# Hybrid trunk layer: squared rstd, a tap on ScalarE, earlier weights, later preparation of x

## The chip, the cores and the metric

The kernel runs on one core of a Trainium2 chip. The metric is the device time of one execution in microseconds (us); for the kernel before it is 1525.38 us, the median of 3 runs (1524.72 to 1525.91).

## The reference

One layer with a depth of 1, for 4096 prompt rows and 32 sample rows of 1024 channels:

```python
hn = rms_norm(x, norm_g)
proj = jnp.einsum('btd,de->bte', hn, w_in)
h_a, b_a, c_a, z_a, a_b, g_b, z_b = jnp.split(proj, SPLITS, axis=-1)     # 7 x 512
conv_a, new_a = causal_dwconv(hist_a, c_a * h_a, conv_a_w)               # 3 taps
out_a = b_a * conv_a * jax.nn.silu(z_a)
v_b = a_b * jax.nn.sigmoid(g_b)
conv_b, new_b = causal_dwconv(hist_b, v_b, conv_b_w)                     # 31 taps
s_b = jax.nn.silu(layer_norm(conv_b + conv_b_bias, ln_b_g, ln_b_b))
out_b = s_b * jax.nn.silu(z_b)
y = x + jnp.concatenate([out_a, out_b], axis=-1) @ w_out
```

A last RMSNorm follows. The rsqrt factor of a row, rstd, is one number for each token; since the product with W_in is linear, it can be multiplied in behind the matmul. For `c_a * h_a` that means rstd twice, so rstd squared.

## The kernel before

The tokens stand in 9 blocks of 460 columns, channels on the partitions. The blocks go by in five units of two blocks (the last has one). A unit has 14 periods, written (n) here, in the order ga0 zz0 hc0 ga1 bz0 hc1 bz1 ga2 zz1 hc2 ga3 bz2 hc3 bz3; each period makes two of the seven sections of W_in, a quarter (128 channels) of each. ga gives v, the input of the 31-tap convolution; hc gives u, the input of the 3-tap one; bz gives the gate of group A; zz that of group B. All products are in fp32 made of three passes with a high and a low part (lines L2344, L2345, L2346).

**Unit 0** (periods 0 to 13) multiplies x as it stands: four tiles (n,0) to (n,3) of 24 matmuls each in a period. Its weights come during the period before: SP loads them (`load_w`), ScalarE casts the high part (`weight_high`, L1502), VectorE takes the low part (`weights_low`, L1895), GpSimd makes sums of them (`weight_sums`, L1195 to L1200, and `sums_low`, L1206), and SP writes both to DRAM for the later units (`store_weights`, `store_sums`). The period's chunks reuse the place of those of two periods before, so their cast waits for that store. Tile (n,0) waits for the first half of `weights_low(n)`. A tile also waits until the PSUM bank that it takes is emptied: tile (n,3) needs the tile six before it, and what empties that one is `v1` or `u1` (L1986) or `scale_tile` (L1889), on VectorE. There a tile is scaled by rstd when it is emptied; hc tiles get the second factor by an extra multiplication `r` of a pair of 908 columns (L1979).

**Units 1 to 3** (periods 14 to 55) use seven Strassen products of 12 matmuls, in the order P1 P5 P6 P2 P7 P3 P4. The sums of x and their low parts (`form_sum`, `form_low`, L1904 to L1923) are made on VectorE from the scaled x of the unit, in the period before a unit starts and in its first (n = 14, 28, 42). Two 1840-column instructions there make the low parts of P3 and P4. Unit 4 and the output phase follow.

**What sets the order.** Every engine's program is written out by hand, in order, and waits on semaphores. On VectorE the 31 taps of each of the convolutions (`tap`, L2085) fill the periods; `tap_quota(n)` says how many each period takes. `finish(n-1)` makes v, u, the taps of the 3-tap convolution (`conv_a`, first tap t0 at L2026, t1 and t2 at L2029) or the gate of group A (`gate_a`, L2066). SP writes the gated group A out (`spill`, L896), and ScalarE may copy a new product into that buffer (`sets`, L1564) when that has landed. In the periods of one unit `prepare_x` loads the rows and columns of x for the next, takes their rstd and scales them (GpSimd, `x_scale`, L1173). GpSimd also forms the output weights (`out_form_step`, L1320, L1323), at one step a period from n = 15 on.

Of the kernel before, what the change touches and what calls it, by code (L numbers as in the profile page):

```python
# [25 lines left out]
TOK = BLOCKS * TB  # L26
STAT_COLS = 4
# [68 lines left out]
def dve_ops(n):  # L96
    taps = ["t0", "t1", "t2"]
    if unit(n) == 0:
        return {"ga": ["v1s", "v1", "v2"], "hc": ["r", "u1s", "u1", "u2"] + taps,
                "bz": ["b1s", "b1", "b2", "zs", "z"], "zz": []}[kind(n)]  # L100
# [59 lines left out]
def tap_quota(n):  # L160
# [5 lines left out]
    if g == G14 - 1 and u < 3:  # L166
        return 1
    if u == 0:
        return 9 if n % 2 else 8
    if g == 0 and u < 4:  # L170
        return 3
    return 11 if u < 4 else 12
# [41 lines left out]
RSTD_MOVES = 6  # L214
# [5 lines left out]
FORM_PERIODS = len(OUT_FORMS) + 1  # L220

# [7 lines left out]
def form_step(n):  # L229

    e, j = divmod(n - II - 1, FORM_PERIODS)
# [7 lines left out]
def build_program(nc, A):  # L239
    ctx = ExitStack()  # L240
    with ctx:
# [99 lines left out]

        def wait_first_rstd(eng, n, blocks=range(2)):
# [105 lines left out]
        first_rstd_made = sem("first_rstd_made")  # L448
        first_rstd_moved = sem("first_rstd_moved")
        first_w_in = [sem(f"first_w_in_{x}") for x in range(4)]  # L450
# [177 lines left out]

        def stat_count(w, b):
# [115 lines left out]
        def _(sp):  # L745
# [14 lines left out]
            def load_st(w, x, h):  # L760
                if w == 1:
# [3 lines left out]
                    if x == 3 and h == 1:  # L765
# [3 lines left out]
                        sp.wait_ge(dve_made, DVE_AT[RSTD_MOVES - 1, "r"])  # L769
# [18 lines left out]
            def prepare_x(n, early):  # L788
                w, g = unit(n) + 1, n % G14
# [233 lines left out]
            store_weights(1)  # L1023
            store_sums(1)

            for n in range(1, II):
# [4 lines left out]
                if n + 2 < II:  # L1031
                    load_w(n + 2)
# [7 lines left out]
            for n in range(II, III):  # L1040
# [3 lines left out]
                for i in range(7):  # L1044
# [4 lines left out]
                    if i == (6 if n % G14 == 0 else 4):  # L1049
# [69 lines left out]
        def _(pool):  # L1119
# [55 lines left out]
            def prepare_x(n):  # L1175
                w, g = unit(n) + 1, n % G14
# [184 lines left out]
            first_gate_times_rstd(0)  # L1361
            sums_low(1)
            weight_sums(2)
            first_gate_times_rstd(1)
            edges(0)
            sums_low(2)
# [69 lines left out]
        def _(act):  # L1436
# [46 lines left out]
            def squares_of_rows(n):  # L1483
                w, g = unit(n) + 1, n % G14
# [3 lines left out]
            def gains(n):  # L1488
                w, g = unit(n) + 1, n % G14
# [55 lines left out]
            def evacuate(n, t):  # L1545
# [3 lines left out]
                if unit(n) == 0:  # L1549
                    if kind(n) != "hc":  # L1550
# [8 lines left out]
                               FUNC[kind(n)]).then_inc(act_made, 1)  # L1559

# [279 lines left out]
        def _(dve):  # L1840
# [782 lines left out]
```

## Time and profile before

| | |
|---|---|
| median of 3 runs | 1525.38 us |
| profiled execution, its own time | 1527.43 us |
| its span, from the first to the last instruction | 1525.6 us |
| TensorE busy | 1506.6 us, 99% |
| VectorE busy | 1325.2 us, 87% |
| ScalarE busy | 588.8 us, 39% |
| GpSimd busy | 658.0 us, 43% |
| granted TensorE clock, mean | 0.996 of full speed |

The span is 1.83 us shorter than the profiled execution's own time, and that execution is 2.05 us above the median. Matmul records overlap: a matmul of 460 columns is shown with some 0.37 us while the next one starts 0.21 us behind it, so the distance between starts tells more than the busy share. PEclk is the granted clock of a stretch: 1.00 is 2.4 GHz and 0.50 is 1.2 GHz.

### The profile page before, as it was taken

The page shows a single profiled execution, that of the slowest core. Times are in us where ns is not written, and L with a number is a line of the kernel's source. Part 1 is how long each engine was busy: PE and PEld are TensorE (multiplying, and loading weights), DVE is VectorE, ACT ScalarE, POOL GpSimd, SP SyncE. Part 2 cuts the span into 40 slices and gives each one's busy share as a digit, 9 for nine tenths or more (in the row PEclk, how much of TensorE's full clock was granted, in tenths as well). Part 3 has the DMA queues.
Part 4 walks back from the last instruction along what each step waited for, and adds up shares of the span by engine and source line. Part 5 has one row for each costly group of instructions (what it writes and reads, how often), then busy time and mean ns, then how long its engine had stood idle before and what let it go on. Part 6 is the DMA issues. An engine that isn't in the chain of part 4 may idle for free.

```text
span 1525.6 us, 19727 instructions
## 1 busy us (share of the span) xinstructions
PE 1506.6 (99%) x7114; PEld 1326.9 (87%) x7114; DVE 1325.2 (87%) x1339; ACT 588.8 (39%) x981; POOL 658.0 (43%) x569
## 2 busy tenths in 40 slices
PE   9999999999999999999999999999999999999998
PEld 8889999988888888888888888888888778888886
DVE  7899999999998899879899894798799788888875
ACT  7543342433342343333253322224444344444433
POOL 4777869312423341243432241116654444444441
PEclk9999999999999999999999999999999999999999
DMA  6798787789998889899878977766877754555541
GB/s 248 291 352 322 278 309 264 273 295 333 313 325 268 271 274 352 299 327 290 276 251 281 314 244 233 240 221 204 243 223 222 257 179 170 177 191 180 179 152 69
DMA packets 119416, 388.75 MB, mean 255 GB/s; under 512 B 17804, under 2 KB 23052, under 8 KB 115736
## 3 DMA queue, kind: packets, MB, share of 16 engines
q1 hardware_dynamic: 116776, 387.36, 74.8%
q8 instruction: 57, 0.93, 0.2%
q10 hardware_dynamic: 2544, 0.14, 0.1%
q14 instruction: 39, 0.32, 0.1%
HBM read 278.98 MB, written 108.47 MB: 254 GB/s over the span
## 4 chain that ended last, share of the span: by engine, by line
PE 92%; DVE 5%; issue 1%; DMA 1%; POOL 1%; ACT 0%; POOLq 0%; DVEq 0%; ACTq 0%
PE ps L2344 30%; PE ps L2346 30%; PE ps L2345 30%; DVE ps L2085 1%; PE ps L2466 0%; DMA outa_spill<-sets 0%; PE ps L2459 0%; DVE xf L1923 0%; PE ps L2479 0%; DMA conv_b<-conv_spill 0%; DVE conv_a_acc L2029 0%; PE ps L2550 0%; PE ps L2554 0%; DVE conv_b L2125 0%; DVE w_ring L1895 0%
## 5 line engine op out<-in xcount | busy, mean ns | idle before, releaser
L2085 DVE SCALAR_TENSOR_TENSOR ps<-v,conv_b_taps,ps 128x920 f32<-128x920 f32 (+2 forms) x580 | 630.6, 1087 | 17.4
L2344 PE MATMUL ps<-xf,w_ring 128*128 128x460 f32 (+1 forms) x1624 | 603.9, 372 | 4.2 <-ACT sets L1564 2.6
L2346 PE MATMUL ps<-xf,w_ring 128*128 128x460 f32 (+1 forms) x1624 | 603.3, 371 | 0.0
L2345 PE MATMUL ps<-xf,w_ring 128*128 128x460 f32 (+1 forms) x1624 | 601.5, 370 | 0.0
L2344 PEld LDWEIGHTS ps<-xf,w_ring 128*128 128x128 f32 x1624 | 305.8, 188 | 39.4 <-ACT sets L1564 3.7
L2345 PEld LDWEIGHTS ps<-xf,w_ring 128*128 128x128 f32 x1624 | 305.8, 188 | 34.0
L2346 PEld LDWEIGHTS ps<-xf,w_ring 128*128 128x128 f32 x1624 | 305.3, 188 | 34.3
L1564 ACT ACTIVATE sets<-ps 128x460 f32<-128x460 f32 x168 | 92.6, 552 | 476.7 <-PE ps L2346 457.2
L1323 POOL TENSOR_TENSOR w_ring<-w_ring_f,w_ring 128x512 fp32r<-128x512 f32 x28 | 39.8, 1422 | 217.1 <-ACT w_ring L1594 217.1
L2344 PE MATMUL ps<-out_forms,w_ring 128*128 128x512 f32 x288 | 114.6, 398 | 2.5 <-DVE h_rows_odd L2273 2.0
L2346 PE MATMUL ps<-out_forms,w_ring 128*128 128x512 f32 x288 | 112.9, 392 | 0.0
L2345 PE MATMUL ps<-out_forms,w_ring 128*128 128x512 f32 x288 | 112.8, 392 | 0.0
L1274 POOL TENSOR_TENSOR sets<-sets 128x460 f32<-128x460 f32 x42 | 55.2, 1315 | 123.1 <-ACT sets L1564 123.1
L1214 POOL TENSOR_TENSOR w_ring<-w_ring_f,w_ring 128x512 fp32r<-128x512 f32 x56 | 75.1, 1352 | 67.7 <-ACT w_ring L1508 67.5
L2344 PE MATMUL ps<-xf 128*128 128x448 f32 (+1 forms) x224 | 84.1, 375 | 3.3 <-DVE v L1986 3.3
L1173 POOL TENSOR_TENSOR x_raw<-x_raw,rstd_spread 128x460 f32<-128x460 f32 x56 | 70.8, 1298 | 32.0 <-DMA rstd_spread<-rstd_spill 32.0
L2346 PE MATMUL ps<-xf 128*128 128x448 f32 (+1 forms) x224 | 83.2, 371 | 0.0
L2345 PE MATMUL ps<-xf 128*128 128x448 f32 (+1 forms) x224 | 82.9, 370 | 0.0
L2344 PEld LDWEIGHTS ps<-out_forms,w_ring 128*128 128x128 f32 x288 | 54.4, 189 | 14.2 <-DVE w_ring L2148 2.4
L2346 PEld LDWEIGHTS ps<-out_forms,w_ring 128*128 128x128 f32 x288 | 54.5, 189 | 12.0
L2273 DVE TENSOR_TENSOR h_rows_odd<-ps,h_rows_odd 128x512 f32<-128x512 f32 x56 | 38.4, 686 | 30.2 <-PE ps L2346 30.2
L2345 PEld LDWEIGHTS ps<-out_forms,w_ring 128*128 128x128 f32 x288 | 54.6, 190 | 11.1
(231 smaller groups left out, 2137.6 us busy)
## 6 DMA issues: line engine op xcount, KB each, us to landing
w_ring<-weight_forms SPq DMA_DIRECT2D x294, 512.0 KB, 5.4
weight_forms<-xf SPq DMA_DIRECT2D x7, 2048.0 KB, 11.5
weight_forms<-w_ring SPq DMA_DIRECT2D x7, 2048.0 KB, 10.4
out_weight_forms<-w_ring SPq DMA_DIRECT2D x28, 512.0 KB, 6.7
w_ring_f<-in_w_in SPq DMA_DIRECT2D x56, 256.0 KB, 3.6
x_raw<-in_xT SPq DMA_DIRECT2D x31, 460.0 KB, 7.0
xf_f<-in_w_in SPq DMA_DIRECT2D x24, 512.0 KB, 6.9
x_row<-in_x_prompt SPq DMA_DIRECT2D x24, 512.0 KB
```

The lines of the kernel that those rows point to most:

```text
L1173: pool.tensor_tensor(part, part, spread[:, 0:TB], ALU.mult).then_inc(x_scaled, 1)
L1214: pool.tensor_tensor(ring[:, slot, 1, :], ring_f32[:, slot, 1, :], ring[:, slot, 0, :].bitcast(F32), ALU.subtract).then_inc(late_lo, 1)
L1274: pool.tensor_tensor(sets[:, s, QC, :], sets[:, s, QC, :], sets[:, s, QD, :], ALU.add).then_inc(c22_made, 1)
L1323: pool.tensor_tensor(low, of, high, ALU.subtract).then_inc(wr_lo, 1)
L1564: act.activation(sets[:, n % 2, quarter, :], ps[:, bank, 0:TB], ACT.Copy).then_inc(copied, 1)
L2085: dve.scalar_tensor_tensor(dst, window, wb[:, j, k:k + 1], part, ALU.mult, ALU.add).then_inc(taps_done, 1)
L2273: dve.tensor_tensor(to, ps[:, bank_of_product(m, i), :], to, ALU.add).then_inc(h_add, 1)
L2344: pe.matmul(out, ahi, bhi, start=(start and x == 0), stop=False, skip_group_check=goes_on)
L2345: pe.matmul(out, ahi, blo, start=False, stop=False, skip_group_check=goes_on)
L2346: mm = pe.matmul(out, alo, bhi, start=False, stop=(stop and x == len(terms) - 1), skip_group_check=goes_on)
```

## The change

The multiplication `r` of the hc tiles in periods 2 and 5 goes away: their B-side tiles are scaled by rstd squared, which ScalarE makes once (`square_first_rstd`), and the plain rstd moves to that place at n = 6. The first tap t0 of unit 0's 3-tap convolution goes to ScalarE (`first_tap_of_conv_a`). The weights of period 3 are loaded, cast and split sooner. `tap_quota` gives periods 2 and 3 fewer taps. `x_step` puts unit 0's preparation of x a period later. `spill(n - 1)` stands at the same place in every period of units 1 to 3, and at a unit's start `finish` stands ahead of P4's low part. The output weights' steps start four periods later.

The diff, cut:

```diff
 def dve_ops(n):
     if unit(n) == 0:
-        return {"ga": ["v1s", "v1", "v2"], "hc": ["r", "u1s", "u1", "u2"] + taps,
+        factor = [] if n < RSTD_MOVES else ["r"]
+        return {"ga": ["v1s", "v1", "v2"], "hc": factor + ["u1s", "u1", "u2"] + taps[1:],
...
 def tap_quota(n):
...
+    if n < 4:
+        return 4 if n == 2 else 6
     if u == 0:
         return 9 if n % 2 else 8
     if g == 0 and u < 4:
         return 3
-    return 11 if u < 4 else 12
+    return (12 if g in (5, 9) else 11) if u < 4 else 12
...
+FORM_START = II + 5
 def form_step(n):
-    e, j = divmod(n - II - 1, FORM_PERIODS)
+    e, j = divmod(n - FORM_START, FORM_PERIODS)
...
+        def x_step(n):
+            return n % G14 - (1 if unit(n) == 0 else 0)
...
             def prepare_x(n, early):
-                w, g = unit(n) + 1, n % G14
+                w, g = unit(n) + 1, x_step(n)
...
             store_weights(1)
+            load_w(3)
             store_sums(1)
...
-                if n + 2 < II:
+                if 3 < n + 2 < II:
                     load_w(n + 2)
...
-                    if i == (6 if n % G14 == 0 else 4):
+                    if i == 4:
                         spill(n - 1)
...
             first_gate_times_rstd(0)
+            weight_sums(2)
             sums_low(1)
-            weight_sums(2)
+            sums_low(2)
             first_gate_times_rstd(1)
             edges(0)
-            sums_low(2)
...
-            def move_first_rstd():
+            def square_first_rstd():
                 act.wait_ge(first_rstd_made, 2)
                 act.wait_ge(w_sum, 8)
                 act.wait_ge(w_lo_w, 4)
+                act.activation(first_rstd_squared(), first_rstd(0), ACT.Square).then_inc(first_rstd_squares, 1)
+
+            def move_first_rstd():
+                act.wait_ge(first_scaled, SCALED_AT[RSTD_MOVES - 1, "B"])
                 act.activation(first_rstd(RSTD_MOVES), first_rstd(0), ACT.Copy).then_inc(first_rstd_moved, 1)
...
+            def first_tap_of_conv_a(n):
+                j, w = which(n), CA_W[0]
+                act.wait_ge(const_in, 112)
+                act.wait_ge(dve_made, DVE_AT[n, "u2"])
+                act.wait_ge(pool_made, POOL_AT[n, "zero"])
+                if j:
+                    act.wait_ge(dve_made, DVE_AT[period_of("bz", 0, j - 1), "z"])
+                act.activation(ca[:, 0:w], u[:, 0:w], ACT.Copy, scale=wa[:, j, 0:1]).then_inc(first_conv_a, 1)
...
             weight_high(2, 3)
+            weight_high(3, 0)
+            weight_high(3, 1)
             evacuate(0, 2)
             for t in range(4):
                 evacuate(1, t)
-            move_first_rstd()
+            square_first_rstd()
...
+                if n == RSTD_MOVES:
+                    move_first_rstd()
...
-                else:
+                elif n > 2:
                     weight_high(n + 1, 0)
                     weight_high(n + 1, 1)
                 evacuate(n, 0)
+                if kind(n - 1) == "hc":
+                    first_tap_of_conv_a(n - 1)
                 evacuate(n, 1)
...
             def scale_tile(n, t):
+                squared = kind(n) == "hc" and n < RSTD_MOVES
                 wait_tile(dve, n, t)
-                wait_first_rstd(dve, n, [t // 2])
+                if squared:
+                    dve.wait_ge(first_rstd_squares, 1)
+                else:
+                    wait_first_rstd(dve, n, [t // 2])
...
                         scale_tile(1, 3)
+                        weights_low(3)
                     first_tile_made(n, "B")
...
                 if uu == 0:
-                    after(n, "u2")
-                    dve.wait_ge(pool_made, POOL_AT[n, "zero"])
-                elif uu == 4:
+                    dve.wait_ge(first_conv_a, j + 1)
+                    for k in range(1, KA):
...
                 scale_tile(n, 0)
-                if n < II - 1:
+                if 2 < n < II - 1:
                     weights_low(n + 1)
                 finish(n - 1)
...
                     form_low(unit(n), P3)
+                    finish(n - 1)
                     form_low(unit(n), P4)
-                    finish(n - 1)
                     taps(TAPS_BEFORE[n])
```

The places in the engines' order. VectorE in periods 1 to 3, before; `w_ring<-xf_f` is the low part of period 3's weights, `sets<-sets,x_raw` is `r`, `u<-` and `v<-` empty tiles:

```order
L1889 TENSOR_TENSOR sets<-ps,x_raw 128x460 x3
L1997 TENSOR_TENSOR v<-ps,sets 128x460
L2082 TENSOR_SCALAR ps<-v,conv_b_taps,conv_b_bias_sb 128x938
L2085 SCALAR_TENSOR_TENSOR ps<-v,conv_b_taps,ps 128x938 x3
L1889 TENSOR_TENSOR sets<-ps,x_raw 128x448
L1895 TENSOR_TENSOR w_ring<-xf_f,w_ring 128x2x512 x2
L2085 SCALAR_TENSOR_TENSOR ps<-v,conv_b_taps,ps 128x938 x2
L1889 TENSOR_TENSOR sets<-ps,x_raw 128x460
L2085 SCALAR_TENSOR_TENSOR ps<-v,conv_b_taps,ps 128x938 x6
L1979 TENSOR_TENSOR sets<-sets,x_raw 128x908
L1984 TENSOR_TENSOR u<-ps,sets 128x32
```

The same place after:

```order
L1926 TENSOR_TENSOR sets<-ps,x_raw 128x460 x3
L1932 TENSOR_TENSOR w_ring<-xf_f,w_ring 128x2x512 x2
L2037 TENSOR_TENSOR v<-ps,sets 128x460
L2127 TENSOR_SCALAR ps<-v,conv_b_taps,conv_b_bias_sb 128x938
L2130 SCALAR_TENSOR_TENSOR ps<-v,conv_b_taps,ps 128x938 x3
L1926 TENSOR_TENSOR sets<-ps,w_ring_f 128x448
L1926 TENSOR_TENSOR sets<-ps,w_ring_f 128x460
L2130 SCALAR_TENSOR_TENSOR ps<-v,conv_b_taps,ps 128x938 x4
L2023 TENSOR_TENSOR u<-ps,sets 128x32
```

The low part stands ahead of v's second half and all taps; four taps and `r` are gone.

VectorE from there to the second job's v, at the end of period 3, before; `xf<-xf_f,xf` is the low part of period 4's weights:

```order
L1997 TENSOR_TENSOR u<-ps,sets 128x460
L1889 TENSOR_TENSOR sets<-ps,x_raw 128x448
L1895 TENSOR_TENSOR xf<-xf_f,xf 128x2x512 x2
L2026 TENSOR_SCALAR conv_a_acc<-u,conv_a_taps 128x910
L2029 SCALAR_TENSOR_TENSOR conv_a_acc<-u,conv_a_taps,conv_a_acc 128x910 x2
L2085 SCALAR_TENSOR_TENSOR ps<-v,conv_b_taps,ps 128x938 x2
L1889 TENSOR_TENSOR sets<-ps,x_raw 128x460
L2085 SCALAR_TENSOR_TENSOR ps<-v,conv_b_taps,ps 128x938 x7
L1984 TENSOR_TENSOR v<-ps,sets 128x32
L1986 TENSOR_TENSOR v<-ps,sets 128x416
```

The same place after:

```order
L2037 TENSOR_TENSOR u<-ps,sets 128x460
L1926 TENSOR_TENSOR sets<-ps,x_raw 128x448
L1932 TENSOR_TENSOR xf<-xf_f,xf 128x2x512 x2
L2059 SCALAR_TENSOR_TENSOR conv_a_acc<-u,conv_a_taps,conv_a_acc 128x910 x2
L2130 SCALAR_TENSOR_TENSOR ps<-v,conv_b_taps,ps 128x938
L1926 TENSOR_TENSOR sets<-ps,x_raw 128x460
L2130 SCALAR_TENSOR_TENSOR ps<-v,conv_b_taps,ps 128x938 x5
L2023 TENSOR_TENSOR v<-ps,sets 128x32
L2025 TENSOR_TENSOR v<-ps,sets 128x416
```

The first tap of the 3-tap convolution is gone from this engine, and three taps of the long one.

VectorE at the start of unit 3 (n = 42), before; the 1840-column rows are `form_low` (`xf`) and `form_sum` (`x_raw`), and `sets<-conv_a_acc,sets` is `gate_a` of the period before:

```order
L1923 TENSOR_TENSOR xf<-x_raw,xf 128x1840
L1916 TENSOR_TENSOR x_raw<-x_raw 128x1840
L1923 TENSOR_TENSOR xf<-x_raw,xf 128x1840 x2
L2066 TENSOR_TENSOR sets<-conv_a_acc,sets 128x920
L2085 SCALAR_TENSOR_TENSOR ps<-v,conv_b_taps,ps 128x920 x3
```

The same place after:

```order
L1960 TENSOR_TENSOR xf<-x_raw,xf 128x1840
L1953 TENSOR_TENSOR x_raw<-x_raw 128x1840
L1960 TENSOR_TENSOR xf<-x_raw,xf 128x1840
L2111 TENSOR_TENSOR sets<-conv_a_acc,sets 128x920
L1960 TENSOR_TENSOR xf<-x_raw,xf 128x1840
L2130 SCALAR_TENSOR_TENSOR ps<-v,conv_b_taps,ps 128x920 x3
```

`gate_a` stands between the low parts of P3 and P4, where it stood behind both.

## Rows read from the trace of the kernel before

**Rows 1.** The page: span, and busy time, share and instructions of each engine.

```profile
span 1525.6 us, 19727 instructions
PE 1506.6 (99%) x7114; PEld 1326.9 (87%) x7114; DVE 1325.2 (87%) x1339; ACT 588.8 (39%) x981; POOL 658.0 (43%) x569
```

**Rows 2.** Waits of TensorE: us in total, times, longest us.

```profile
PE ps L2344 <- DVE v L1986: 3.3, 1, 3.3
...
PE ps L2344 <- DVE w_ring L1895: 1.2, 1, 1.2
```

**Rows 3.** Stretches of unit 0: us, PE busy (x), PEclk, DMA share, GB/s.

```profile
69.30:75.61 6.31, 5.14 (x26) 1.00 0.96 323
75.61:80.50 4.89, 4.89 (x26) 1.00 0.98 363
...
105.23:115.36 10.13, 6.81 (x26) 0.83 0.76 290
```

**Rows 4.** The same view at two unit starts.

```profile
559.63:562.14 2.51, 2.51 (x13) 1.00 0.92 339
562.14:565.55 3.41, 2.78 (x14) 1.00 0.92 279
799.09:818.84 19.75, 17.34 (x74) 0.91 0.83 269
```

**Rows 5.** Timeline, VectorE, unit 0: start, us, line, operation [idle before <- releaser].

```profile
43.11 2.36 DVE L1895 TENSOR_TENSOR xf<-xf_f,xf 128x1024 fp32r<-128x1024 f32 x2 [2.32 <-ACT xf L1502]
...
52.08 0.63 DVE L1857 TENSOR_TENSOR conv_b_out<-x_raw,ps 128x460 f32<-128x460 f32 x1
...
69.33 3.44 DVE L1895 TENSOR_TENSOR w_ring<-xf_f,w_ring 128x1024 fp32r<-128x1024 f32 x2
...
82.85 1.10 DVE L1979 TENSOR_TENSOR sets<-sets,x_raw 128x908 f32<-128x908 f32 x1
...
85.66 3.96 DVE L1895 TENSOR_TENSOR xf<-xf_f,xf 128x1024 fp32r<-128x1024 f32 x2
89.54 1.72 DVE L2026 TENSOR_SCALAR conv_a_acc<-u,conv_a_taps 128x910 f32<-128x910 f32 x1
91.30 5.32 DVE L2029 SCALAR_TENSOR_TENSOR conv_a_acc<-u,conv_a_taps,conv_a_acc 128x910 f32<-128x910 f32 x2
...
99.42 8.60 DVE L2085 SCALAR_TENSOR_TENSOR ps<-v,conv_b_taps,ps 128x938 f32<-128x938 f32 x7
...
108.03 0.58 DVE L1986 TENSOR_TENSOR v<-ps,sets 128x416 f32<-128x416 f32 x1
```

**Rows 6.** Timeline, the other engines in unit 0's first periods.

```profile
45.12 5.39 POOL L1206 TENSOR_TENSOR w_ring<-w_ring_f,w_ring 128x1024 fp32r<-128x1024 f32 x2 [2.48 <-ACT w_ring L1502]
...
50.53 0.32 SPq L823 DMA_DIRECT2D weight_forms<-w_ring  x1
...
53.59 0.93 PE L2473 MATMUL ps<-conv_b_out,ones 128*128 128x460 f32 x2
...
64.95 0.95 ACT L1468 ACTIVATE w_ring_f<-x_raw 128x920 f32<-128x920 f32 x1
```

**Rows 7.** Timeline around the start of unit 3.

```profile
760.66 1.12 DVE L2066 TENSOR_TENSOR sets<-conv_a_acc,sets 128x920 f32<-128x920 f32 x1
...
797.14 5.14 DVE L1923 TENSOR_TENSOR xf<-x_raw,xf 128x1840 fp32r<-128x1840 f32 x2
...
804.42 0.32 SPq L896 DMA_DIRECT2D outa_spill<-sets  x1
...
811.47 0.55 ACT L1564 ACTIVATE sets<-ps 128x460 f32<-128x460 f32 x1 [10.39 <-DMA outa_spill<-sets]
```

**Rows 8.** Timeline, GpSimd and VectorE at the end of unit 0.

```profile
253.86 4.61 POOL L1173 TENSOR_TENSOR x_raw<-x_raw,rstd_spread 128x460 f32<-128x460 f32 x4
...
268.57 4.77 POOL L1206 TENSOR_TENSOR w_ring<-w_ring_f,w_ring 128x1024 fp32r<-128x1024 f32 x2
...
276.10 2.06 DVE L1904 TENSOR_TENSOR xf_f<-x_raw 128x1840 f32<-128x1840 f32 x1
```

More of the change, by code:

```diff
@@ L26 @@
 TOK = BLOCKS * TB
+RSTD_MOVES = 6
 STAT_COLS = 4
@@ L213 @@
 FIRST_BANKS, SUM_BANKS = [7, 5], [6, 5]
-RSTD_MOVES = 6
 OUT_FORMS = [P1, P2, P3, P5, P7, P6, P4]
@@ L340, in first_rstd, with first_rstd_squared @@
             return ring_f32[:, RSTD_SLOT, :, :].rearrange("p l m -> p (l m)")[:, 0:2 * TB]
+        def first_rstd_squared():
+            return ring_f32[:, RSTD_SLOT, :, :].rearrange("p l m -> p (l m)")[:, 0:2 * TB]
         def wait_first_rstd(eng, n, blocks=range(2)):
@@ L448, in build_program @@
         first_rstd_made = sem("first_rstd_made")
+        first_rstd_squares = sem("first_rstd_squared")
         first_rstd_moved = sem("first_rstd_moved")
+        first_conv_a = sem("first_conv_a_tap_0")
         first_w_in = [sem(f"first_w_in_{x}") for x in range(4)]
@@ L768, in load_st @@
                         sp.wait_ge(pool_made, POOL_AT[RSTD_MOVES - 2, "r"])
-                        sp.wait_ge(dve_made, DVE_AT[RSTD_MOVES - 1, "r"])
                 else:
@@ L1175, in prepare_x @@
             def prepare_x(n):
-                w, g = unit(n) + 1, n % G14
+                w, g = unit(n) + 1, x_step(n)
                 if w > 4:
@@ L1483, in squares_of_rows @@
             def squares_of_rows(n):
-                w, g = unit(n) + 1, n % G14
+                w, g = unit(n) + 1, x_step(n)
                 if w <= 4 and 1 <= g <= 4 * blocks_of(w):
@@ L1488, in gains @@
             def gains(n):
-                w, g = unit(n) + 1, n % G14
+                w, g = unit(n) + 1, x_step(n)
                 if w <= 4 and 2 <= g < 2 + 4 * blocks_of(w):
@@ L1882, in scale_tile @@
             def scale_tile(n, t):
+                squared = kind(n) == "hc" and n < RSTD_MOVES
                 wait_tile(dve, n, t)
-                wait_first_rstd(dve, n, [t // 2])
+                if squared:
+                    dve.wait_ge(first_rstd_squares, 1)
+                else:
+                    wait_first_rstd(dve, n, [t // 2])
                 (wait_a_free, wait_d_free, wait_b_free, wait_c_free)[t](dve, n)
                 cols = tile_cols(n, t)
-                rows = first_rstd(n)[:, TB * (t // 2):TB * (t // 2 + 1)]
+                rows = (first_rstd_squared() if squared else first_rstd(n))[:, TB * (t // 2):TB * (t // 2 + 1)]
                 dve.tensor_tensor(sets[:, n % 2, QUARTER[TILE_QUARTER[t]], cols], ps[:, bank_of(n, t), cols], rows[:, cols],
@@ L1964, in first_tile_made @@
                     dve.wait_ge(pool_made, POOL_AT[n, "r"])
+                elif unit(n) == 0 and n < RSTD_MOVES:
+                    dve.wait_ge(first_scaled, SCALED_AT[n, name])
                 elif unit(n) == 0:
@@ L1974, in multiply_in @@
                 s = n % 2
-                if unit(n) == 0 and kind(n) == "hc":
+                if unit(n) == 0 and kind(n) == "hc" and n >= RSTD_MOVES:
                     wait_first_rstd(dve, n)
@@ L2014, in conv_a @@
                 if uu == 0:
-                    after(n, "u2")
-                    dve.wait_ge(pool_made, POOL_AT[n, "zero"])
-                elif uu == 4:
+                    dve.wait_ge(first_conv_a, j + 1)
+                    for k in range(1, KA):
+                        if k > 1:
+                            after(n, f"t{k - 1}")
+                        dve.scalar_tensor_tensor(ca[:, 0:w], u[:, k:k + w], wa[:, j, k:k + 1], ca[:, 0:w],
+                                                 ALU.mult, ALU.add).then_inc(dve_made, 1)
+                    return
+                if uu == 4:
                     after(n, "u1")
```

## Prediction

> **What bounds the kernel now.** I read the page first: TensorE is busy for 1506.6 of 1525.6 us, VectorE for 87% [rows 1]. So time can only come from places where TensorE stands still or runs at the lower clock, and the change must be judged place by place. The list of what TensorE waited for names VectorE twice in unit 0: once for v (L1986), 3.3 us, and once for the low weights (L1895), 1.2 us [rows 2]. The windows then give the price of each place as the distance from the start of one tile to the next, which also holds what a lower clock costs. A normal tile takes 4.89 us; the one that waits for period 3's weights takes 6.31, so **A** is 1.42 us; tile (4,3), which waits for v of period 3, takes 10.13 at a mean granted clock of 0.83, so **B** is 5.24, of which 10.13 x 0.17 = 1.7 is clock at the 1.2 GHz level [rows 3]. A Strassen product takes 2.51 us; the one at 562.14, (29,P6), takes 3.41, so **C** is 0.90; at the start of unit 3 six products take 19.75 where 15.06 would do, so **D** is 4.69 [rows 4]. Together 1.42 + 5.24 + 0.90 + 4.69 = 12.25 us.
>
> D's chain can be followed in the timeline [rows 7]. VectorE makes the low parts of P3 and P4 (797.14 for 5.14), then the gate, and SP issues the spill at 804.42. ScalarE's copy of the new product into that buffer starts at 811.47 and waited 10.39 us for this transfer: 7.05 us from issue to landing. P6 of period 43 needs the bank that this copy empties. P3 and P4 of period 42 also started a little late, since P4's low part ended at 802.28 and was due at 799.09 + 2.51 = 801.60 [rows 4, 7].
>
> **A: sooner weights.** VectorE's split of period 3's weights ran from 69.33 [rows 5], just as TensorE wanted it. It now stands ahead of v's second half. Its inputs come later than one might think: ScalarE's cast reuses chunks that `store_sums(1)` must first have sent. That store was issued at 50.53, right behind `sums_low(1)`, which took 5.39 from 45.12 [rows 6]. GpSimd now makes four sums for period 2 ahead of it. I bound these by the two 2.70 us halves of `sums_low` from above and by nothing hidden from below, so 2.7 to 5 us of delay, an issue at 53 to 55.5. With the transfer's time taken between 7 and 10 us (7.05 is the one that rows 7 show for a smaller store), the cast can begin at 60 to 65.5. Two casts of about a microsecond each (as the 0.95 us ScalarE instruction on 920 columns [rows 6]) and half of the 3.44 us split [rows 5] put the first half at 63 to 68.3, against 69.3 due. A goes, with 1 to 6 us to spare: -1.42.
>
> This list has a price in front. TensorE's matmul for block 1's mean square starts at 53.59, when VectorE's sum has ended at 52.71 [rows 5, 6]: 0.88 us of slack. Four GpSimd sums now run beside the VectorE work of 43 to 52. The split at 43.11 took 2.36 us alone, the one at 69.33 3.44 beside GpSimd [rows 5]: 1.08 for a pair. So VectorE ends 0 to 1.5 us later and TensorE loses 0 to 0.6; I take 0.3, nearer to the one pair.
>
> The Trainium skill speaks against this move: by its page SBUF — State Buffer, section Who interferes with whom, a VectorE instruction with two SBUF inputs and a GpSimd instruction that reads SBUF exclude each other for the whole instruction. The rows agree that there is a price, but 1.08 for two instructions is less than two whole GpSimd instructions. As a mechanism of this kernel: if each of the two splits at 43.11 waits out one GpSimd instruction of 2.70 (half of 5.39 [rows 6]), VectorE ends 5.4 later and TensorE loses 5.4 - 0.9 = 4.5; the sum below would be 7.4 instead of 11.6, the time 1518.0.
>
> **B: what VectorE has queued ahead of v of period 3.** From 69 to 108 its list loses seven taps (8.60 us for seven), r (1.10) and t0 (1.72), together 11.42 us [rows 5]; the split of period 3 only changes its place. v's first half ended at 108.03 + 0.58 = 108.61, so 97.2 if nothing else moves. TensorE wants it at 105.23 less A's 1.42, plus 0.3: 104.1. From the other side: the split of period 4 started at 85.66 and hangs on its raw weights and on ScalarE's casts, which do not come sooner. If it still starts at 85.66, there follow its 3.96, t1 and t2 with 5.32, six taps at 1.23, one tile emptied (0.63) and v (0.8): 103.7. Both ends lie before 104.1. I take 100, since SP's and ScalarE's lists shrink a little too. The later weights can push v's second half of period 0 by up to 3 us; that shifts the lower end to 100 and leaves the upper one. B goes: -5.24, its clock with it.
>
> t0 costs ScalarE about 0.95 us (its 920-column instruction [rows 6]); it stands behind period 4's casts and the emptying of (3,0), while VectorE is still in the 3.96 us split, so t1 waits 0 to 1 us for it. That is a new wait in VectorE's queue, and behind it stand six taps and v: with it, the upper end becomes 104.7, a stall of 0.6. The square on ScalarE replaces a copy of equal size at the same place. Periods 4 to 13 keep their taps, and period 5 saves r and t0 again (2.82), so no tile there comes closer to a wait. The taps left out come back as one more (1.23) in periods with 11, where VectorE's 13% of idle time is 2.3 us a period. Cost 0.
>
> **x a period later.** The last `x_scale` of unit 1 moves behind `sums_low(13)`: before, that ended at 268.57 + 4.77 = 273.3, with the 4.61 of `x_scale` ahead of it [rows 8]. So the pair still ends near 273.3, and VectorE's first sum for unit 1 starts at 276.10: 2.8 us of slack, and both shift with TensorE. SP's loads of weights now stand behind the sending of rstd in two periods; the weights arrive a period ahead. Cost 0, and up to 1 us at n = 14, where ScalarE's t0 also comes in.
>
> **C and D: unit starts.** The gate now precedes P4's low part, so the spill is issued sooner by half of 5.14, 2.6 us; and the slot of the spill in SP's list comes earlier. GpSimd's output weight step next to it is gone at n = 42. With P3's low part at 2.57 (beside GpSimd) or 2.07 (alone, as row 276.10 has for a like form [rows 8]) and the gate at 1.12 alone (760.66 [rows 7]) or 2.1 as now, the spill leaves at 800.3 to 801.9 and lands at 807.4 to 808.9; the copy takes 0.55, so P6 can start at 807.9 to 809.5, and it is due at 799.09 + 4 x 2.51 = 809.1. So this wait goes, its clock too. At n = 28 the same step of 2.6 us covers the 0.90.
>
> What is late next is **P4's low part itself**, which now stands behind the gate: 797.14 + 2.07 + 1.12 + 2.07 = 802.4 with nothing beside it, 797.14 + 2.57 + 2.1 + 2.57 = 804.4 as crowded as now, against 801.6 due. VectorE should come to 797.14 somewhat sooner, since GpSimd also slowed the low part ahead of it; I take 0.6 to 1 us. So 0 to 2.8 us of D come back, and I take 0.2; for n = 14 and 28 together 0.1, at most 1.5.
>
> **Sum.** 12.25 - 0.3 (mean square) - 0.3 (P4's low parts) = 11.6 us. The profiled execution is 1525.6 in span and 1527.43 in all; it would become 1514.0 and 1515.8. The change is counted off the median of the runs, 2.05 lower: 1525.38 - 11.6 = 1513.8. With every unknown at its good end it is 1513.1; a wait elsewhere that happens to vanish may give 1.5 more.
>
> **Rivals.**
> 1. *P4's low part takes the place of the spill.* Same gain in unit 0, but 2.8 at n = 42 and 1.5 at the other starts come back: 11.6 - 4.0 = 7.6, so 1517.8. For it: the due time is missed by 0.8 even at the bare durations. Against: GpSimd is quiet there now. Chance 0.14.
> 2. *B stays, in whole or half.* If period 4's weights or ScalarE's t0 hold VectorE beyond the upper end of 104.7 by a few us, the wait returns with its clock: gain 6.4, so 1519.0. Against: VectorE, not a transfer, is busy from 85.66 to 108. Chance 0.08.
> 3. *The exclusion of VectorE and GpSimd*, worked out above: 1518.0. The 0.88 us of slack is small, but the row at 69.33 speaks for a partial price. Chance 0.05.
> 4. *Slower: x of unit 1 comes a GpSimd period late.* `x_scale` waits for the spread of rstd, which SP sends a period later by two transfers. If one lands after GpSimd has come to it, all of GpSimd's list waits, `weight_sums(13)` and `sums_low(13)` with it, and VectorE's sum at 276.10 slips by up to a period of 19.6 us. Slack is 2.8, so TensorE would stand for up to 16.8 at n = 14, plus some 1.7 of clock: 1513.8 + 18.5 = 1532. It decides from a slip of about 15 us, where it eats the whole gain. For it: GpSimd's own list leaves only those 2.8 us. Against: the sending and the use move by the same period. Chance 0.08.
>
> That the low weights or v simply do not come sooner is in 2. My forecast, all four places gone up to 1 us, has 0.65.
>
> **How the numbers follow.** A measurement of this kernel tells 0.2%, 3.05 us, from no change. Faster holds the forecast and rivals 1 to 3 (0.92), less some 0.05 for two of them coming together, which leaves less than 3 us: 0.87. Same is that 0.05; slower is rival 4 with 0.08. The range goes from 1511.5 (good end and 1.5 more) to 1519.5 (rivals 1 to 3); what it leaves out is rival 4 and pairs of rivals.
>
> **What would show it.** Right: no wait of TensorE on L1895's or L1986's counterpart at 69 and 105, tiles of 4.9 us and clock 1.00 from 69 to 113; `v` of period 3 by 104; six products at the start of unit 3 in 15.1 to 15.3 us; the copy by ScalarE there with no 10 us wait. Wrong: a wait of over 0.6 us at the mean square's matmul (rival 3); products P4 at n = 14, 28, 42 waiting on the low part by over 0.5 us (rival 1); a gap at n = 14 with GpSimd waiting on `rstd_spread` (rival 4).

## The result, and the profile after

The changed kernel takes 1515.74 us (median of 4 runs, 1515.21 to 1518.39) against 1525.45 for the kernel before: 9.71 us less, ratio 0.9941 with a 95% interval of 0.9927 to 0.9954. The forecast was 1513.8, in a range of 1511.5 to 1519.5. Between the two profiled executions the difference is larger: 1527.43 to 1515.54, 11.89 us, where the sum gave 11.6.

The page of the changed kernel, answering to [rows 1]:

```profile
span 1513.7 us, 19727 instructions
PE 1501.2 (99%) x7114; PEld 1322.8 (87%) x7114; DVE 1308.3 (86%) x1333; ACT 594.1 (39%) x986; POOL 653.5 (43%) x569
```

What TensorE waited for in it (us in total, times, longest). The waits on `v` and on the low weights [rows 2] are gone; the longest that are left belong to the output phase and to the first microseconds:

```profile
PE ps L2389 <- DVE h_rows_odd L2318: 2.0, 1, 2.0
PE ps L2524 <- POOL ident L1140: 1.8, 1, 1.8
PE ps L2389 <- DVE h_rows_even L2318: 1.1, 3, 0.6
```

The windows that answer to [rows 3, 4]: tile (3,0), tile (4,3), product (29,P6), the six products at the start of unit 3 (us, PE busy (x), PEclk, DMA share, GB/s):

```profile
69.35:74.22 4.87, 4.87 (x26) 1.00 0.77 253
103.83:108.85 5.02, 5.02 (x25) 1.00 0.98 386
555.38:557.90 2.52, 2.52 (x13) 1.00 0.93 231
791.46:807.13 15.67, 15.40 (x74) 1.00 0.98 324
```

The first three places are down to their plain length (4.89 and 2.51 us) or 0.13 above it; the last keeps 0.6 of its 4.7 us. VectorE in unit 0, answering to [rows 5]:

```profile
43.22 4.06 DVE L1932 TENSOR_TENSOR xf<-xf_f,xf 128x1024 fp32r<-128x1024 f32 x2 [2.35 <-ACT xf L1519]
...
52.79 0.63 DVE L1890 TENSOR_TENSOR conv_b_out<-x_raw,ps 128x460 f32<-128x460 f32 x1
...
63.79 2.35 DVE L1932 TENSOR_TENSOR w_ring<-xf_f,w_ring 128x1024 fp32r<-128x1024 f32 x2
...
85.62 3.64 DVE L2059 SCALAR_TENSOR_TENSOR conv_a_acc<-u,conv_a_taps,conv_a_acc 128x910 f32<-128x910 f32 x2 [0.60 <-ACT conv_a_acc L1586]
...
97.66 0.58 DVE L2025 TENSOR_TENSOR v<-ps,sets 128x416 f32<-128x416 f32 x1
```

The split of period 3's weights begins 5.5 us sooner; v of period 3 ends at 98.24 instead of 108.61. At the start of unit 3 (VectorE, SP, ScalarE), answering to [rows 7]:

```profile
789.32 2.06 DVE L1960 TENSOR_TENSOR xf<-x_raw,xf 128x1840 fp32r<-128x1840 f32 x1
791.31 1.10 DVE L2111 TENSOR_TENSOR sets<-conv_a_acc,sets 128x920 f32<-128x920 f32 x1
792.34 2.06 DVE L1960 TENSOR_TENSOR xf<-x_raw,xf 128x1840 fp32r<-128x1840 f32 x1
...
792.44 0.32 SPq L908 DMA_DIRECT2D outa_spill<-sets  x1
...
799.85 0.56 ACT L1591 ACTIVATE sets<-ps 128x460 f32<-128x460 f32 x1 [7.56 <-PE ps L2391]
```

The copy now waits for TensorE, no longer for the spill. And GpSimd and VectorE at the end of unit 0, answering to [rows 8]: VectorE does wait for `x_scale`, by 1.06 us, and TensorE doesn't feel it.

```profile
264.66 5.49 POOL L1186 TENSOR_TENSOR x_raw<-x_raw,rstd_spread 128x460 f32<-128x460 f32 x4
...
270.28 2.09 DVE L1941 TENSOR_TENSOR xf_f<-x_raw 128x1840 f32<-128x1840 f32 x1 [1.06 <-POOL x_raw L1186]
```

**A measure by place.** Every kernel here issues the same 7114 matmuls in the same order. So the start of the same matmul in two traces can be compared, and the growth of that lead from one place to the next is what the place gained or lost. Against the profiled execution of the kernel before (us; "to 839" contains the start of unit 3, "to 868" the loads of weights told of below):

| kernel | A, to 74 | B, to 124 | to 194 | unit 1, to 318 | C, to 612 | D, to 839 | to 868 | tail | all |
|---|---|---|---|---|---|---|---|---|---|
| changed kernel | 1.43 | 5.11 | 0 | 0.18 | 0.88 | 4.07 | 0 | 0.29 | 11.89 |
| the same, again | 1.43 | 5.11 | 0 | 0.20 | 0.88 | 4.09 | 0 | -0.11 | 11.59 |
| starts_alone | 0 | 0.20 | 0 | -1.56 | 0.88 | 1.88 | 0 | -0.10 | 1.46 |
| quota_alone | 0 | 5.11 | 0 | -0.66 | 0.88 | 3.18 | -0.62 | -1.95 | 5.56 |
| late_weights | 0 | 5.11 | 0 | 0.01 | 0.88 | 4.10 | 0.01 | 0.06 | 10.19 |
| old_quota | 1.43 | -0.75 | 0 | -0.25 | 0.88 | 1.88 | 0 | 0.22 | 3.11 |
| carry_alone | 0 | 1.61 | -1.57 | -0.26 | 0.37 | 3.13 | 0 | 0.50 | 3.52 |
| gate_behind | 1.43 | 5.11 | 0 | 0.20 | 0.88 | 3.38 | -4.05 | 0.62 | 7.28 |
| forms_early | 1.43 | 5.11 | 0 | 0.11 | 0.53 | 3.93 | -4.53 | -0.14 | 6.14 |
| carry_more | 1.43 | 5.11 | 0 | 0.10 | 0.88 | 3.95 | -4.24 | 0.02 | 6.88 |
| gate_gap | 1.43 | 5.11 | 0 | 0.20 | 0.88 | 3.73 | -0.94 | 0.54 | 10.30 |
| carry_gap | 1.43 | 5.11 | 0 | 0.15 | 0.88 | 4.67 | 0 | -0.05 | 11.52 |
| rt_x_back | 1.43 | 5.11 | 0 | 0.20 | 0.88 | 4.09 | -1.57 | -0.29 | 10.00 |

The tail holds everything behind 868. What a row lacks to "all", or has over it (up to 0.7 us), comes in the first 64 us, where kernels with the same work differ as well (the changed kernel loses 0.07, carry_gap 0.67).

### The profile page after: what moved, and what is told of

Same layout as the page of the kernel before. It is cut to its first block, busy times and chain, and to the rows that moved or that the text cites. A ratio compares the mean times of both kernels' runs of the same rounds, so it can differ in the third digit from the quotient of the medians.

```text
span 1513.7 us, 19727 instructions
## 1 busy us (share of the span) xinstructions
PE 1501.2 (99%) x7114; PEld 1322.8 (87%) x7114; DVE 1308.3 (86%) x1333; ACT 594.1 (39%) x986; POOL 653.5 (43%) x569
## 4 chain that ended last, share of the span: by engine, by line
PE 97%; DVE 2%; POOL 0%; DMA 0%; issue 0%; ACT 0%; POOLq 0%; DVEq 0%; ACTq 0%
PE ps L2389 32%; PE ps L2391 31%; PE ps L2390 31%; PE ps L2511 0%; PE ps L2504 0%; PE ps L2524 0%; DMA conv_b<-conv_spill 0%; PE ps L2595 0%; PE ps L2599 0%; DVE conv_b L2170 0%; DVE h_rows_odd L2325 0%; POOL w_ring_f L1299 0%; DVE ps L2186 0%; DVE w_ring L2193 0%; DVE h_rows_odd L2318 0%
## 5 line engine op out<-in xcount | busy, mean ns | idle before, releaser
L1186 POOL TENSOR_TENSOR x_raw<-x_raw,rstd_spread 128x460 f32<-128x460 f32 x56 | 67.2, 1235 | 33.5 <-DMA rstd_spread<-rstd_spill 33.5
L2389 PEld LDWEIGHTS ps<-out_forms,w_ring 128*128 128x128 f32 x288 | 54.1, 188 | 15.4 <-DVE w_ring L2193 2.4
L2391 PEld LDWEIGHTS ps<-out_forms,w_ring 128*128 128x128 f32 x288 | 54.0, 188 | 11.7
L1525 ACT ACTIVATE w_ring<-w_ring_f 128x512 fp32r<-128x512 f32 x56 | 35.0, 631 | 74.3 <-DMA w_ring_f<-in_w_in 74.1
## 6 DMA issues: line engine op xcount, KB each, us to landing
weight_forms<-w_ring SPq DMA_DIRECT2D x7, 2048.0 KB, 11.3
```

What stands on the lines that cost most here:

```text
L1186: pool.tensor_tensor(part, part, spread[:, 0:TB], ALU.mult).then_inc(x_scaled, 1)
L1525: act.activation(ring[:, slot, 0, :], ring_f32[:, slot, 1, :], ACT.Copy).then_inc(late_hi, 1)
L2389: pe.matmul(out, ahi, bhi, start=(start and x == 0), stop=False, skip_group_check=goes_on)
L2391: mm = pe.matmul(out, alo, bhi, start=False, stop=(stop and x == len(terms) - 1), skip_group_check=goes_on)
```

## The experiments

**starts_alone**: the kernel before with the three edits at the unit starts.

```diff
+FORM_START = II + 5
-    e, j = divmod(n - II - 1, FORM_PERIODS)
+    e, j = divmod(n - FORM_START, FORM_PERIODS)
...
-                    if i == (6 if n % G14 == 0 else 4):
+                    if i == 4:
...
                     form_low(unit(n), P3)
+                    finish(n - 1)
                     form_low(unit(n), P4)
-                    finish(n - 1)
```

> The kernel before with only the edits at the unit starts: spill at the same place in every period, the gate ahead of P4's low part, the output weights' steps four periods later. Theory (four separate places): C (0.9 us) and D (4.7 us) go, P4's low part costs 0.3 to 0.5, so 5.1 to 5.3 us less than before (1520.2), while the distances at 69 us (1.4) and at 105 us (5.2 with its clock) stay as they were. Rival (P4's low part takes the place of the spill): less than 2 us gained.

Measured: 1525.63 us (11 runs) against 1526.44, ratio 0.9994 (0.9983 to 1.0004). C goes, but D gives 1.88 only, and unit 1 loses 1.56: P4's low part stands behind the gate and is late at n = 14 and 42, P3's at n = 42 too. The rival was right in the sum.

D taken apart shows what these edits did and what they didn't. The same starts, divided behind P4 and behind the first matmul of P6, the one that waits for the copy (us gained; the last part holds the lower clock and late weights):

| kernel | P3 and P4 | P6's wait for the copy | behind it | D |
|---|---|---|---|---|
| starts_alone | -1.84 | 2.19 | 1.54 | 1.88 |
| old_quota | -1.85 | 2.19 | 1.54 | 1.88 |
| quota_alone | 0.95 | 0.69 | 1.54 | 3.18 |
| carry_alone | 0.95 | 0.63 | 1.55 | 3.13 |
| changed kernel | 0.35 | 2.19 | 1.54 | 4.07 |
| gate_behind | 0.87 | 2.19 | 0.33 | 3.38 |
| carry_gap | 0.95 | 2.19 | 1.54 | 4.67 |

So the edits at the unit starts do remove the whole wait for the copy, alone too. The copy waits for TensorE here; the spill landed at 805.25, so it would have been in time without the 1.84 us too:

```profile
809.89 0.56 ACT L1565 ACTIVATE sets<-ps 128x460 f32<-128x460 f32 x1 [9.07 <-PE ps L2347]
```

The traces point to the place of the spill in SP's list. In the kernels with the old place it landed 7.0 (before), 7.8 (carry_alone) and 7.6 us (quota_alone) behind its issue; with the new place, in eleven traces, 2.9 to 6.2. The view of DMA issues for the kernel before and starts_alone (count, KB, us to landing):

```profile
outa_spill<-sets SPq DMA_DIRECT2D x1, 460.0 KB, 7.0
...
outa_spill<-sets SPq DMA_DIRECT2D x1, 460.0 KB, 3.8
```

Half of the 1.84 us, at P3, comes of the third edit, the later steps of the output weights. One of them now lies beside t1 and t2 of period 40's convolution (`conv_a`), which take 0.92 us longer, and VectorE comes that much later to the low parts (kernel before, then starts_alone, VectorE and GpSimd):

```profile
773.40 2.39 DVE L2029 SCALAR_TENSOR_TENSOR conv_a_acc<-u,conv_a_taps,conv_a_acc 128x920 f32<-128x920 f32 x2
...
773.73 3.31 DVE L2030 SCALAR_TENSOR_TENSOR conv_a_acc<-u,conv_a_taps,conv_a_acc 128x920 f32<-128x920 f32 x2
...
773.10 1.75 POOL L1321 TENSOR_TENSOR w_ring_f<-w_ring_f 128x512 f32<-128x512 f32 x1
```

The pair takes 3.31 in old_quota and in the changed kernel too, and 2.39 in quota_alone and forms_early, which keep the steps at their old place. The other half, at P4, comes on top: its low part now stands behind the gate (1.10) and takes 3.05 us beside GpSimd, where the changed kernel's takes 2.06.

**quota_alone**: the kernel before with the new numbers of taps only.

```diff
+    if n < 4:
+        return 4 if n == 2 else 6
...
-    return 11 if u < 4 else 12
+    return (12 if g in (5, 9) else 11) if u < 4 else 12
```

> The kernel before with only the new tap_quota. Theory: seven taps (8.6 us) go from VectorE's list ahead of v of period 3, more than the 3.4 us that v was late, so the whole of B goes, clock too: 5.2 us less (1520.2); A (1.4 us) stays, and so do C and D. Rival (the list hangs on period 4's weights, or on r and t0): v is still late, B stays in part and less than 3 us is gained.

Measured: 1522.11 (6 runs), ratio 0.9975 (0.9964 to 0.9987). B goes whole. What was not expected: C goes too, and D gives 3.18, with the unit starts as they were. P3's and P4's low parts are in time, the wait for the copy is 1.2 us instead of 1.9, and the lower clock doesn't follow it. A wait of 1.6 us at the tail, for GpSimd's weights, takes back part of it.

**late_weights**: the changed kernel with period 3's weights as before (`load_w(3)`, `weight_sums(2)`, `weight_high(3, ...)` and `weights_low(3)` back in their places).

> The changed kernel with the load, cast, sums and split of period 3's weights where they were before. Theory: TensorE waits at tile (3,0) again, 1.2 to 1.4 us, and nowhere else: 1.4 us more than the changed kernel, 1517.1. Rival (the sooner weights also carry B, since the split took 3.4 us beside v's taps): v of period 3 is late again and 5 us or more come back.

Measured: 1518.51 (5 runs, 1517.24 to 1522.74). Against the changed kernel the trace loses A, 1.43 us, and nothing else above 0.25: the wait for `w_ring` is back, v of period 3 still in time.

**old_quota**: the changed kernel without the new quotas of periods 2 and 3.

```diff
-    if n < 4:
-        return 4 if n == 2 else 6
```

> The changed kernel with the old tap_quota in periods 2 and 3 (8 and 9 taps); its 12 in the later periods stay. Theory: v of period 3 ends 8.6 us later than the 98.2 of the changed kernel, less up to 2.2 us that VectorE stands idle there now, so at 104.6 to 106.8, against 104.0 due: a wait of 0.6 to 2.8 us, 1.7 more if the clock falls: 0.6 to 4.5 us come back. Rival (the factor r and the tap t0, 2.8 us, were enough): no wait, nothing comes back.

Measured: 1524.34 (11 runs), ratio 0.9983 (0.9973 to 0.9992): 2.1 us below the kernel before in the same comparison, where the changed kernel was 9.7 below in its own. More came back than the 0.6 to 4.5 us expected, since D lost 2.2 as well. TensorE's wait for v is back, and it is as long as in the kernel before, although r, t0 and the late split are gone (waits of TensorE):

```profile
PE ps L2387 <- DVE v L2023: 3.6, 1, 3.6
```

VectorE's timeline in the same kernel:

```profile
67.45 0.64 DVE L2035 TENSOR_TENSOR v<-ps,sets 128x460 f32<-128x460 f32 x1 [1.07 <-POOL sets L1364]
...
89.68 6.52 DVE L2057 SCALAR_TENSOR_TENSOR conv_a_acc<-u,conv_a_taps,conv_a_acc 128x910 f32<-128x910 f32 x2
...
107.61 0.58 DVE L2023 TENSOR_TENSOR v<-ps,sets 128x416 f32<-128x416 f32 x1
```

v ends at 108.19, 0.4 us sooner than before; t1 and t2 took 6.52 where they took 5.32 [rows 5]. And with the job ends of the old plan, D gives 1.88 as in starts_alone.

So D needs the tap plan too: it brings P3's and P4's low parts back in time. The traces show how: in the plan of before, the eleventh long convolution (the tenth, counted from 0) ends in period 38, and VectorE then waits 4.93 us for v of the next; all 11 taps of period 39 come behind it. VectorE's timeline in the kernel before:

```profile
739.01 0.64 DVE L2000 TENSOR_TENSOR v<-ps,sets 128x460 f32<-128x460 f32 x1 [4.93 <-ACT sets L1575]
```

In the changed kernel one last tap (`conv_b_out`) of that convolution is left for period 39 and is done ahead of the wait:

```profile
724.80 1.16 DVE L2130 SCALAR_TENSOR_TENSOR conv_b_out<-v,conv_b_taps,ps 128x920 f32<-128x920 f32 x1
731.48 0.64 DVE L2040 TENSOR_TENSOR v<-ps,sets 128x460 f32<-128x460 f32 x1 [5.51 <-ACT sets L1602]
```

From v on VectorE has no long idle time until n = 42, so a tap less behind v is 1.2 us sooner at the low parts. **carry_alone** tries this with one number in the kernel before:

```diff
+    if n == 37:
+        return 6
```

> The kernel before with one number changed: five taps fewer in period 37, so that three of the tenth long convolution's last taps stand ahead of v at the start of period 39, where VectorE waited 4.9 us for TensorE, and only 8 taps instead of 11 behind it. New theory (D was VectorE's lateness out of period 39): VectorE reaches the low parts of P3 and P4 of n = 42 some 3.6 us sooner, the gate ends by 801, the spill lands by 808, and D's 4.7 us shrink to below 0.5 with none of the edits at the unit start. The theory of the prediction (order of gate and low part, place of the spill, GpSimd beside them): D stays at over 3 us.

Measured: D gives 3.13 with nothing changed at the unit start; the theory of the prediction said below 1.7, the new one 4.2 or more. VectorE came to the low parts 1.5 us sooner, not 3.6, the gate ended at 801.87, and TensorE still waited 1.3 us for the copy, which waited for the spill. The new theory holds in kind. Its size can't be set against that of the unit starts, since the two overlap: either of them alone takes away the lower clock behind the wait (1.54). The time shows no gain (1525.62, ratio 1.0005, 0.9994 to 1.0017, 12 runs): the table has a loss of 1.57 behind B, a wait for v of another period.

This trace also shows that B's clock need not fall. It has the same wait for v, 3.3 us, with the clock at 1.00 behind it (us, PE busy (x), PEclk, DMA share, GB/s). That place is 1.6 us shorter than in the trace of before, where the clock fell; in starts_alone (a wait of 3.4 us) and old_quota (3.6) it fell as well:

```profile
105.40:113.80 8.40, 5.13 (x25) 1.00 0.81 323
```

**gate_behind**: the changed kernel with the old order of gate and low part.

```diff
-                    finish(n - 1)
                     form_low(unit(n), P4)
+                    finish(n - 1)
```

> The changed kernel with the gate behind P4's low part again. Theory of the prediction: the spill leaves 2.1 us later, C's 0.9 us and much of D come back, 2 us or more. New theory: in the changed kernel VectorE is a tap sooner and GpSimd does not slow it; the gate ends at 794.4, the spill lands at 801.5, the copy ends at 802.0 against 801.6 due: 0.4 us come back and P4's low part, 0.4 us late now, is on time: 0 to 0.5 us in all.

Measured at D: 3.38 instead of 4.07, C unchanged. The copy's wait for the spill costs nothing (799.57 against 799.85); what is lost is a wait for a product's weights at 807. So with VectorE in time and GpSimd quiet the order of the gate doesn't matter to the copy. It does to SP, which issues in order: the spill waits for the gate, and the loads behind it leave 3.2 us later. The one that the product at 807 needs landed at 807.81 instead of 804.67. SP's first load behind the spill, in the changed kernel and then here:

```profile
792.80 0.43 SPq L839 DMA_DIRECT2D w_ring<-weight_forms  x1
...
796.03 0.43 SPq L839 DMA_DIRECT2D w_ring<-weight_forms  x1
```

The time is 1520.16 (5 runs, 1519.27 to 1520.49), 3 to 5 us more than the changed kernel, mostly for another loss: 4.05 us at 843. Whether it follows from the late loads is not shown; the next two kernels have it with the gate in its new place. The waits of TensorE in gate_behind:

```profile
PE ps L2389 <- DMA w_ring<-weight_forms: 3.4, 2, 2.4
```

The late product in its timeline, with the clock's fall behind it (0.72 and 0.59 us a matmul instead of 0.37):

```profile
845.71 0.72 PE L2389 MATMUL ps<-xf,w_ring 128*128 128x460 f32 x1 [2.37 <-DMA w_ring<-weight_forms]
```

**forms_early**: the changed kernel with `FORM_START = II + 1`.

> The changed kernel with the output weights' steps beginning at n = 15 again. Theory: GpSimd's two instructions lie beside the low part of P4 at n = 42 (3.05 instead of 2.06 us where they did) and at n = 28, so P4 waits 1.0 us longer at n = 42 and up to 1 us at n = 28; 1 to 2 us more than the changed kernel. Rival (the place of these steps does not matter): the same time within 0.3 us in the trace.

Measured: P4's low part takes 3.16 beside GpSimd instead of 2.06, and P4 waits 0.67 instead of 0.42; C gives 0.53 instead of 0.88. Half of the least that was expected, 0.5 us in all, since t1 and t2 are 0.92 shorter again. The profiled execution (1521.31) loses 4.53 at 843 as well; the four others took 1515.29 to 1516.33.

**carry_more**: the changed kernel with four taps carried over v of period 39.

```diff
+    if n == 37:
+        return 9
```

> The changed kernel with three taps fewer in period 37: four instead of one tap stand ahead of v in period 39. New theory: VectorE comes 3.6 us sooner to n = 42, P4's low part is on time and the 0.42 us that are left of D go; nothing else moves: 0.4 us less than the changed kernel. Rival (what is left there is the low part's own length, or GpSimd): P4 still starts 0.4 us late.

Measured: P4's wait is gone, as expected. But a load at 807 and one at 843 were late, 1517.55 (5 runs, 1515.44 to 1520.57).

Three kernels thus met the same obstacle: a load of weights late at 843. The account that gate_gap and carry_gap test is that TensorE no longer stands still in D and comes there with the DMA engines full. The window from 820 to 840 in the kernel before (columns as above, the DMA share is the last but one):

```profile
820.00:840.00 20.00, 20.00 (x97) 1.00 0.89 302
```

The same window in the changed kernel:

```profile
820.00:840.00 20.00, 20.00 (x98) 1.00 1.01 343
```

And in gate_behind:

```profile
820.00:840.00 20.00, 20.00 (x97) 1.00 1.02 346
```

The weights' loads issued in that window, in the view of DMA issues (count, KB each, median us to landing), in the kernel before:

```profile
w_ring<-weight_forms SPq DMA_DIRECT2D x8, 512.0 KB, 5.9
```

In the changed kernel:

```profile
w_ring<-weight_forms SPq DMA_DIRECT2D x9, 512.0 KB, 8.5
```

In gate_behind, where a product's weights came 2.4 us late:

```profile
w_ring<-weight_forms SPq DMA_DIRECT2D x8, 512.0 KB, 11.3
```

**gate_gap** (from gate_behind) and **carry_gap** (from carry_more) move the last seven output weights' steps, with their loads and stores, out of periods 43 to 46:

```diff
 def form_step(n):
+    if n > 42:
+        n -= 4
+        if n < 43:
+            return None
     e, j = divmod(n - FORM_START, FORM_PERIODS)
```

> The kernel gate_behind (the gate behind P4's low part), which lost 2.7 us at 843 to a late load of weights and 1.7 to the clock, with the last seven output weights' steps moved from periods 43 to 49 to periods 47 to 53. Theory (the DMA engines are full from 820 to 840, share 1.02, and what the steps load and store there delays the product's weights): no wait at 843, share below 0.97 there, 4 us less than gate_behind: 1516. Rival (the late load comes of SP's queue or of where TensorE stands by then): the wait stays at over 2 us.

Measured: 1517.08 (6 runs, 1516.70 to 1517.92), 3.1 us less than gate_behind, every execution below all of gate_behind's. The loss at 843 shrinks from 4.05 to 0.94, with the clock at 1.00 from 840 to 860, and the same window has a lower share:

```profile
820.00:840.00 20.00, 20.00 (x97) 1.00 0.97 319
```

The move of the steps takes away most of the loss, not the whole; that it does so by their traffic, and not by their work on the engines, is argued from the share.

> The kernel carry_more (four taps ahead of v in period 39) with the same move of the last seven output weights' steps. If both theories hold, neither P4's 0.4 us at n = 42 nor a wait at 843 is left, and the time is at or below the changed kernel's: 1514.5 to 1515.5 in nearly all executions. Rival: steps crowded into periods 47 to 53 cost as much there as they save.

Measured: 1515.11 (5 runs, 1514.93 to 1515.93), ratio 0.9931 (0.9917 to 0.9946). No loss at 843, D whole (4.67), and no execution above 1516. It is the shortest of all here, though its interval overlaps that of the changed kernel.

> The changed kernel as it is, again, to see how its executions spread. Theory (a load of weights at 840 us that lands late in some executions, with the clock's fall behind it, costs 4.4 us when it does): most executions at 1515 to 1516.5, some at 1518 to 1521; the median 9.5 to 10.5 us below that of the kernel before. Rival (a steady loss of 2 us against the profile): all executions within 1 us of 1517 to 1518.

Measured: 1515.20, 1515.56, 1515.85 and 1518.08, 1518.13, 1518.47; median 1516.96, ratio 0.9942 (0.9928 to 0.9957), 8 us below the 1524.93 of the kernel before in the same comparison, less than the 9.5 to 10.5 expected. With the first four, six of ten executions lie at 1515.2 to 1516 and four at 1518.1 to 1518.5. No trace of an execution of the second kind was taken. The late load at 843 may be what they have, but it is not shown: their 2.7 us lie between the 0.94 to 1.57 and the 4.05 to 4.53 that the traces of the other kernels lose there.

**rt_x_back**: the changed kernel with r and t0 on VectorE and x prepared a period earlier again.

> The changed kernel with three of its parts undone: the factor r and the tap t0 back on VectorE, and the preparation of x in unit 0 a period earlier again. Theory (the smaller quota alone carries B, with 6 us to spare where v of period 3 ends at 98.2 and is due at 104): v ends near 101 to 103, no wait at 105, nothing comes back. Rival (these parts are needed there or in periods 4 to 9, where VectorE had no idle time before): TensorE waits for v or u in one of them, 1 us or more.

Measured: unit 0 as in the changed kernel, to 0.01 us; v of period 3 ends at 100.75 and no tile waits. So these three parts aren't needed there, though r and t0 on VectorE end v 2.5 us later. The time, 1520.44 (7 runs, 1516.88 to 1521.70), is 3.5 us more, and its trace (of a shorter execution, 1517.44) loses 1.57 at 843. Why an edit of unit 0 meets that obstacle stays open.

## Why the prediction was right, and where it was off

**The sum in the trace.** A 1.42 forecast, 1.43 measured; B 5.24 and 5.11; C 0.90 and 0.88; D 4.69 less 0.2, and 4.07. Reading the price of a place as the distance of starts, clock included, held to 0.2 us but for D, which keeps 0.6, most of it since P4's low part is late by 0.42 us.

**The mean square.** 0.3 was taken, 0.07 was lost (the lead at 64 us), no more than executions differ there. The split beside GpSimd's sums took 4.06 instead of 2.36, so the price was 1.70 and not the 1.08 of the row at 69.33; but the next instruction, which had stood beside `sums_low`, fell from 2.25 to 1.14, and VectorE's sum ended 0.71 later, within the slack of 0.88. Rival 3 did not come: its 5.4 us would have shown. The rule of the Trainium skill (SBUF — State Buffer, Who interferes with whom), that a VectorE instruction with two SBUF inputs contends with a GpSimd instruction that reads SBUF, has its direction right here, 1.70 us for two instructions; the mechanism itself no run isolates.

**A and B.** The chain of A was right: the store left at 54.83, the cast began at 61.32, the split at 63.79. For B the bound from above (103.7) held and the value taken (100) was near 98.24. But the account of parts was off: "r (1.10) and t0 (1.72)" aren't needed. The quota alone removes B; with r and t0 back on VectorE (rt_x_back) v ends 2.5 us later and still in time. Without the quota, r, t0 and the weights together move v by 0.4 us only, since v's second half then comes 4.4 us later (67.45) and t1 and t2 run longer.

**C and D: the wait went as said, but not for the price said.** "So this wait goes, its clock too" is right: the edits at the unit starts remove it whole, 2.19 and 1.54 us, alone as well as with the rest. The reason given was right in half. It was the order of the gate, 2.6 us sooner, with a transfer of 7.05; but the order undone leaves the copy in time (gate_behind), and the spill's earlier slot in SP's list, named without a price, went with a transfer of 2.9 to 6.2 us.

The step that failed is the small term for P4's low part: "VectorE should come to 797.14 somewhat sooner, since GpSimd also slowed the low part ahead of it; I take 0.6 to 1 us", and so "I take 0.2". With these edits alone VectorE came 0.9 us later, counted from TensorE's place, because GpSimd's moved step lies beside t1 and t2, P4's low part took 3.05 beside GpSimd, and 1.84 us were lost at P3 and P4, and 1.56 in unit 1: rival 1. What saved the term is the step costed at nothing, "the taps left out come back as one more (1.23) in periods with 11". Moving seven taps also moved the ends of the convolutions, one tap came to lie ahead of a wait of 5 us, VectorE came 1.2 us sooner, and P4's low part took 2.06. That only 0.6 us were left of D was luck. C goes by the unit starts alone and by the tap plan alone, so the whole change doesn't tell which removed it.

**The median.** The failed term is "The change is counted off the median of the runs, 2.05 lower". It assumes that the median execution of before holds all that its trace holds. The sum was right for the traces (11.6 against 11.89) and too large for the medians (9.71). Which stretch the median execution of before lacks is open. A fall of the clock may be it: carry_alone shows B's wait without one, 1.6 us less. But three of the four traces with that wait have the fall. On the other side, the changed kernel sometimes gives back 2.7 us; the prediction asked which engine comes late next, but not what the DMA engines do once TensorE stops giving them pauses.

## What to carry to other kernels

Where an engine's list is full, ask of every moved piece of work on which side of that engine's own waits it lands: filler work that fits into a wait is free ahead of it, and behind it delays all that follows. Ask also what the moved work lies beside on the other engines: a step of GpSimd, moved off the low parts, cost VectorE 0.92 us at another place. When two edits both shorten a wait, run each alone, and divide the place into its waits before comparing their gains. Price each place by the start of the same matmul in both traces; a median gain can be smaller than the trace's when the traced execution of before is longer than its median. When stalls go, look at the DMA share and the times to landing just behind them: here loads of 512 KB took 5.9 us to land in the kernel before and 8.5 in the changed one.

## What was not expected of the hardware

A full share (1.01 to 1.02 at some 345 GB/s over 20 us) went with a time to landing of 8.5 to 11.3 us for 512 KB, against 5.9 at a share of 0.89. A wait of TensorE of 3.3 to 3.6 us at the same place had the clock's lower level behind it in three traces (mean 0.83 to 0.84 over the tile) and not in a fourth (3.3 us, 1.00). A store of 460 KB landed 7.0 to 7.8 us behind its issue at one place in SP's list and 2.9 to 6.2 at an earlier one. Two VectorE instructions that took 2.39 us took 3.31 beside one GpSimd instruction.
